# A new order of work at the layer-norm boundaries of a two-layer decoder trunk, and one modulation chunk moved

**Profile.** How to read it: one execution, slowest core, us unless ns; L and a number is a source line. 1 busy time by engine, 2 the same in 40 slices (tenths; PEclk the granted TensorE clock), 3 DMA queues, 4 the chain that set the end, 5 groups by cost and what they waited for, 6 DMA issues and landing times.

```text
span 2609.7 us, 32462 instructions
## 1 busy us (share of the span) xinstructions
PE 2450.8 (94%) x12343; PEld 1948.8 (75%) x12343; DVE 1812.2 (69%) x2792; ACT 1042.6 (40%) x1217; POOL 35.3 (1%) x67
## 2 busy tenths in 40 slices
PE   5797779999999999999999999969999999999998
PEld 1485237887888888888878888848788888888886
DVE  7346967776778776877668876797677754555457
ACT  1343014454443443434453444454644434443442
POOL 0000000000000000000000000000000000000000
PEclk9799779999999999999999999779999999999999
DMA  9755978867988888888548888505588866656664
GB/s 340 293 193 191 367 279 281 290 212 231 307 277 298 285 282 276 287 287 269 193 156 274 283 280 276 171 17 197 159 297 283 274 192 189 191 187 194 192 212 151
DMA packets 310170, 627.32 MB, mean 240 GB/s; under 512 B 30240, under 2 KB 30656, under 8 KB 309760
## 3 DMA queue, kind: packets, MB, share of 16 engines
q1 hardware_dynamic: 305728, 611.35, 69.8%
q0 software_dynamic: 4288, 13.90, 1.8%
HBM read 623.05 MB, written 2.10 MB: 240 GB/s over the span
## 4 chain that ended last, share of the span: by engine, by line
PE 82%; DMA 7%; DVE 6%; ACT 2%; issue 2%; SPq 1%; DVEq 0%; ACTq 0%
PE psA L1725 38%; PE psB L1725 37%; DMA col_raw<-in_ada_w 5%; PE psM L1489 2%; PE psT L1458 1%; DVE w_lo L897 1%; DMA w_raw<-in_dsa_in_w 1%; ACT w_hi L642 1%; DMA w_raw<-in_ffn_w_in 1%; DVE score L1307 0%; PE psM L1473 0%; PE psT L1613 0%; DMA w_raw<-in_s_glu_w 0%; PE psM L1470 0%; DVE soft L1339 0%
## 5 line engine op out<-in xcount | busy, mean ns | idle before, releaser
L897 DVE TENSOR_TENSOR w_lo<-w_raw,w_hi 128x1024 fp32r<-128x1024 f32 x748 | 912.6, 1224 | 604.4 <-ACT w_hi L642 599.9
L642 ACT ACTIVATE w_hi<-w_raw 128x1024 fp32r<-128x1024 f32 x748 | 791.5, 1060 | 1129.4 <-PE psB L1725 503.9
L1725 PE MATMUL psA<-w_hi,hT_hi 128*128 128x512 f32 (+1 forms) x1168 | 460.9, 395 | 16.6 <-DVE w_lo L897 14.8
L1725 PE MATMUL psB<-w_hi,hT_hi 128*128 128x512 f32 x1152 | 455.9, 396 | 3.4 <-DVE w_lo L897 3.3
L1725 PE MATMUL psA<-w_hi,hT_lo 128*128 128x512 f32 (+1 forms) x1168 | 457.2, 391 | 0.0
L1725 PE MATMUL psA<-w_lo,hT_hi 128*128 128x512 f32 (+1 forms) x1168 | 457.0, 391 | 0.0
L1725 PE MATMUL psB<-w_hi,hT_lo 128*128 128x512 f32 x1152 | 449.3, 390 | 0.0
L1725 PE MATMUL psB<-w_lo,hT_hi 128*128 128x512 f32 x1152 | 449.0, 390 | 0.0
L914 DVE SCALAR_TENSOR_TENSOR ada_acc<-ada_raw,csil,ada_acc 128x512 f32<-128x512 f32 x420 | 314.0, 748 | 14.6
L1725 PEld LDWEIGHTS psA<-w_hi,hT_hi 128*128 128x128 f32 x1168 | 224.0, 192 | 64.5 <-DVE w_lo L897 18.7
L1725 PEld LDWEIGHTS psA<-w_hi,hT_lo 128*128 128x128 f32 x1168 | 224.1, 192 | 45.4
(11 more groups left out here) (349 smaller groups left out, 2174.1 us busy)
## 6 DMA issues: line engine op xcount, KB each, us to landing
w_raw<-in_ffn_w_in SPq DMA_DIRECT2D x352, 512.0 KB, 4.5
ada_raw<-in_ada_w SPq DMA_DIRECT2D x448, 256.0 KB, 5.0
w_raw<-in_ffn_w_out SPq DMA_DIRECT2D x176, 512.0 KB, 4.6
col_raw<-in_ada_w SPq DMA_DIRECT2D x160, 512.0 KB, 6.7
w_raw<-in_dsa_in_w SPq DMA_DIRECT2D x112, 512.0 KB, 4.8
w_raw<-in_s_glu_w SPq DMA_DIRECT2D x64, 512.0 KB, 5.2
w_raw<-in_s_in_w SPq DMA_DIRECT2D x32, 512.0 KB, 4.0
w_raw<-in_dsa_out_w SPq DMA_DIRECT2D x32, 512.0 KB, 5.2
```

Of the source, the lines that this page charges most:

```text
L642: nc.scalar.activation(high(u), w_raw[:, u % RING], ACT.Copy).then_inc(w_hi_ready, 1)
L897: V.tensor_tensor(low(u), w_raw[:, u % RING], high(u).bitcast(F32), ALU.subtract).then_inc(w_lo_ready, 1)
L1725: ins = MM(PS[s][:, t, 0:r.width], a_[:, kt, tok], b_[:, kk, 0:r.width], start=kt == 0 and m == 0, stop=k == r.units - 1 and kk == UK - 1 ...
```

**Old kernel.**

| what | value |
|---|---|
| median of 3 runs | 2610.26 us |
| the profiled execution: its own time, its span | 2611.36 us, 2609.7 us |
| TensorE busy | 2450.8 us, 94% |
| VectorE busy | 1812.2 us, 69% |
| ScalarE busy | 1042.6 us, 40% |
| DMA, mean over the span | 240 GB/s |
| subtraction `w_lo` (L897), 748 times | 1224 ns each, 912.6 us in all |
| split `w_hi` (L642), 748 times | 1060 ns each, 791.5 us in all |
| step of a modulation chunk (L914), 420 times | 748 ns each, 314.0 us in all |

**Task.**

```python
for i in range(DEPTH):                               # DEPTH = 2
    mod = c_act @ ada_w[i] + ada_b[i]                # the modulation, 6 x 2048 wide
    sh1, sc1, g1, sh2, sc2, g2 = split(mod, 6)
    h = x * (1.0 + sc1) + sh1
    y = s5_mixer(h, ...) if i % 2 == 0 else dsa_mixer(h, ...)
    x = layer_norm(ALPHA * x + (1.0 + g1) * y, ln_g[i, 0], ln_b[i, 0])
    h = x * (1.0 + sc2) + sh2
    x = layer_norm(ALPHA * x + (1.0 + g2) * swiglu(h, ffn_w_in[i], ffn_w_out[i]), ln_g[i, 1], ln_b[i, 1])
return x
```

**Modification.** Three things. The modulation chunks of layer 1 are renumbered: the last block of layer 0's output product takes chunk 17, the runs after it take one number more, and the attention's output projection takes none; the attention waits for 24 stored chunks and not 23. At the layer-norm boundaries ScalarE and VectorE do their work in a new order. TensorE transposes the last block of half 1 one unit earlier.

```diff
@@ runs
-                runs += [Run("rope", 4, dsa_in_w[0], (0, NB), layer=1, ada=[(1, 4, 17)], before="ln"),
-                         Run("v", 2, dsa_in_w[0], (2 * D, 2 * D + NB), layer=1, ada=[(0, 2, 20)]),
-                         Run("idx", 1, dsa_in_w[0], (3 * D, 3 * D + NB), layer=1, ada=[(0, 1, 22)]),
+                runs += [Run("rope", 4, dsa_in_w[0], (0, NB), layer=1, ada=[(1, 4, 18)], before="ln"),
+                         Run("v", 2, dsa_in_w[0], (2 * D, 2 * D + NB), layer=1, ada=[(0, 2, 21)]),
+                         Run("idx", 1, dsa_in_w[0], (3 * D, 3 * D + NB), layer=1, ada=[(0, 1, 23)]),
...
-                         Run("z", 2, dsa_out_w[0], (0, NB), layer=1, part=2, ada=[(0, 1, 23)], before="attention")]
+                         Run("z", 2, dsa_out_w[0], (0, NB), layer=1, part=2, before="attention")]
...
-                z_ada = [[[(0, 2, 6)], [(0, 2, 12)], []], [[(0, 1, 27)], [], []]][layer][part]
+                z_ada = [[[(0, 2, 6)], [(0, 2, 12)], [(0, 1, 17)]], [[(0, 1, 27)], [], []]][layer][part]
...
-        attn_out_chunks = 23
+        attn_out_chunks = 24
@@ ScalarE, across
                 half_h(new, 0, 2)
+                std(new.norm, 1)
                 hi_unit(u + 4)
                 half_h(new, 0, 3)
                 hi_unit(u + 5)
-                std(new.norm, 1)
+                half_h(new, 1, 0)
                 hi_unit(u + 6)
-                half_h(new, 1, 0)
-                half_h(new, 1, 1)
                 hi_unit(u + 7)
-                for g in range(2, 4):
+                for g in range(1, 4):
                     half_h(new, 1, g)
@@ VectorE, across
                 normalise(0, 2)
+                half_lo(new, 0, 0)
                 normalise(0, 3)
-                half_lo(new, 0, 0)
                 lo_unit(u + 1)
                 half_lo(new, 0, 1)
                 lo_unit(u + 2)
                 half_finish(r, new.norm, 1)
+                half_lo(new, 0, 2)
                 lo_unit(u + 3)
-                half_lo(new, 0, 2)
-                lo_unit(u + 4)
                 moments(new.norm, 1)
                 normalise(1, 0)
                 half_lo(new, 0, 3)
+                lo_unit(u + 4)
+                normalise(1, 1)
                 lo_unit(u + 5)
-                normalise(1, 1)
+                normalise(1, 2)
+                normalise(1, 3)
+                half_lo(new, 1, 0)
                 lo_unit(u + 6)
-                half_lo(new, 1, 0)
-                normalise(1, 2)
                 lo_unit(u + 7)
-                normalise(1, 3)
-                half_lo(new, 1, 1)
-                for g in range(2, 4):
+                for g in range(1, 4):
                     half_lo(new, 1, g)
@@ TensorE, across
-                        if t == 1 and k == 2:
+                        if t == 1 and k == 1:
                             half_turn(new, 1, 3)
```

**After the run.** Run time went up by 1.1%.

The changed kernel takes 2639.48 us (2637.78 to 2639.82), the kernel before 2609.67 us: a ratio of 1.0114 with a 95% interval of 1.0097 to 1.0132, some 30 us slower. The profiled execution of the changed kernel took 2637.47 us; its span is 2635.8 us.

What follows compares the result with a forecast made beforehand. The prediction took TensorE as the bound at the layer-norm boundaries. 9 us for three boundaries plus 1 us for the chunk, less half a microsecond per boundary, gave 2618.5 us, between 2611 and 2625; slower 0.72.

Steps and rivals of the forecast that it cites:

- 9 us for the three layer-norm boundaries: At the three layer-norm boundaries together: the new order of work makes the kernel 9 us slower.
- 1 us for the moved modulation chunk: In the 12-unit block that receives the chunk: buffers hide most of VectorE's extra work, leaving 1 us lost.
- VectorE's 20.5 us of work against 19 us of TensorE's work: In the chunk's new block: seven subtractions of 1.22 us and 16 pieces of 0.75 us, within 19 us of TensorE work.
- ScalarE idle 3.4 us: At a boundary: ScalarE, done at 1335.9, idles 3.4 us until the second half's square root, which ends near 1339.35.
- the fifth unit's subtraction late: At a boundary: the fifth subtraction ends about 1344.3; TensorE, free at about 1340.1, idles some 4 us.
- the eighth unit ending 1.5 us later: At a boundary: the sixth-to-eighth units end near 1353.7 us, against 1352.2 before.
- the prediction's terms, from 1344.3 us on: At a boundary: fifth unit 1.4, transposes 0.35, h block 2.1, split 1.0, subtraction 1.2 us.
- 3 us a boundary: Per layer-norm boundary: 1.5 us later end, plus some 1.2 us per idle stretch that lowers the clock, taken as 3 us.
- The 1.5 us that the prediction took off again: Where weights are streamed after the boundaries: half a microsecond per boundary may come back.
- The prediction's strongest rival: At all three boundaries: the root does not hold ScalarE up, 2.64 us waits go, 12 us won, 2598 us; faster given 0.1.
- The chunk's old place: Attention output projection: TensorE is busy 83.00 of 83.00 us, so taking the chunk out wins nothing.
- the price that the prediction put on an idle stretch: At the boundaries: some 1.2 us more for each TensorE idle stretch that lowers the granted clock.

**Why the prediction went wrong.**

The prediction was slower, 2618.5 us, with 9 us for the three layer-norm boundaries and 1 us for the moved modulation chunk. The measured time is 2639.48 us. The mechanism at the boundaries was seen rightly; the chunk cost 20.4 us and not 1 us, and it is the main cause.

- **The moved chunk: the step that failed.** The prediction set VectorE's 20.5 us of work against 19 us of TensorE's work and let the buffers hide the difference, for 1 us. With the chunk alone moved the kernel took 2630.39 us, 20.4 us more than the 2609.97 before. Throughput was not the question: in the changed kernel the block that took the chunk lasted 57.17 us, from its first matmul to the next block's, against 33.87 before, and VectorE was busy 31.55 us of it. The cost is a circular wait between the queue of loads and VectorE, whose programs both run in order. The sixteen pieces of a chunk pass through eight buffers. In this block of 12 units they are packed into seven units, two or three to each, where a block of 16 units spreads them over eleven. VectorE's program sums the first pieces, loaded with the second unit of the block, only behind its subtraction of the fifth (pieces queued from 1248.55 us on were summed from 1268.02). The ninth piece is the first to want a used buffer. In a block of 16 units it is queued with the seventh unit, two units behind the one whose subtraction it depends on; here it is queued with that fifth unit itself. So the queue stops, the next weight load waits behind the piece, and the next pieces then depend on that very load. Each unit then takes a full trip of about 8 us (load 4.4 us, split 1.06, subtraction 1.1, chunk step 0.76, issue of a chunk load 0.33), where TensorE needs one every 2.7 us. TensorE stood 13.86 us for the low part of the SwiGLU's last block, which VectorE had behind these steps, and its next matmuls took 0.63 us each, 0.39 before the wait.
- **What shows it.** With the same chunk in the same block, and only its loads placed two weight units later in the queue, that block fell to 36.83 us and the kernel to 2610.73 us, a ratio to before of 1.0006 (0.9997 to 1.0015). Bytes, pieces and VectorE's work were the same, and the loads ran at 249 GB/s where the changed kernel had 155. So the order in the queue made the loss, not the amount of work.
- **The boundaries: the mechanism as forecast, the size a little low.** The prediction had ScalarE idle 3.4 us at the second half's square root, which now stands ahead of the fifth unit's split; the trace has 3.17. It had the fifth unit's subtraction late and the eighth unit ending 1.5 us later in spite of its shorter wait; in layer 1's boundary that unit started 1.9 us later, counted from the boundary's start. (On the old trace's times the prediction's terms, from 1344.3 us on, add up to 1350.35 us for that start; with the 2.7 us that the unit took before they give an end at about 1353.0, not the 1353.7 it names.) It gave 3 us a boundary. With the new order alone the kernel took 2621.06 us, 11.1 more than before, 3.7 a boundary. With the root put back in its old place and the rest of the order kept it took 2612.93 us, so the root's place is 8.1 of the 11.1 us. The 1.5 us that the prediction took off again, half a microsecond a boundary won later, did not show: with the order alone the boundaries grew by 11.6 us in the profile and the kernel by 11.1.
- **What was to be won did not come.** The change was to shorten TensorE's wait at the eighth weight unit of a boundary. In the changed kernel this wait went from 2.64 to 1.73 us in one boundary and stayed at 2.64 in the other two. A wait at the sixth unit, about 1.0 us, went; a wait at the fifth appeared: 3.81, 2.53 and 3.80 us. The prediction's strongest rival, that a root which holds nothing up would win 12 us, does not come true with the root put back either: the eighth unit still waited 2.64, 2.63 and 2.64 us, and the kernel was 3.0 us slower than before.
- **The chunk's old place: right.** In the attention's output projection TensorE was full before, and without the chunk a stretch of 84.57 us took 84.55.
- **The range.** It ran to 2625 us, since the chunk's price came only from a comparison of busy times. The trace before had a warning: in the block that was to take the chunk, the queue of loads waited 13 times, 32.6 us in all, and only for weight subtractions, so it was already running ahead as far as these let it. Asking there what a chunk load would wait for would have opened the range.

**What to carry to other kernels.**

When a second stream of loads is put into a queue that runs in order, count the buffers against how far the queue runs ahead, not only the bytes and the busy time: a load that waits for a buffer holds back every load behind it, and the wait becomes circular if the freeing step stands behind one of those. Issue the loads with the short ring as late as their user allows. On an engine that feeds another, a step with late inputs (here a 0.2 us square root) belongs behind the work whose inputs are already there.

**What the runs showed of the hardware.**

The granted clock does not answer to equal waits in the same way in each execution. TensorE waited the same 2.63 us at the eighth unit of the last boundary in the kernel before and with the chunk alone moved, where this boundary's order is the same, after the same products and a like wait (1.01 and 1.02 us) at the sixth unit. Before, its next matmuls took 0.63 us each and the boundary 36.29 us at a mean granted clock of 0.95; with the chunk alone they took 0.50 us and less and the boundary 34.65 us at 1.00 (the windows view, before and then with the chunk alone):

```profile
1849.87:1886.16 36.29, 32.65 (x148) 26.18 (x147) 21.40 (x31) 25.76 (x51) 0.00 (x0) 0.95 0.41 117
```

```profile
1868.82:1903.47 34.65, 30.99 (x148) 25.01 (x147) 21.41 (x30) 25.74 (x51) 0.00 (x0) 1.00 0.42 123
```

So the price that the prediction put on an idle stretch, some 1.2 us, is one that comes or does not come. Single boundaries differ by 1 to 3 us with no change in their program (the first took 36.74 us before, 35.44 with the chunk alone moved and 38.27 with its loads two units later); the timed runs decide. In the changed kernel's boundary of layer 1, after a wait of 2.26 us, the slow matmuls start 0.43 us apart (1362.21, 1362.64), the fast ones 0.23 us (1367.41, 1367.64). The Trainium skill, "TensorE: Matmul & The Clock Gate", in the section "Wait — 56ns, not 53.3ns?", gives 426.7 ns from start to start for 512 columns at 1.2 GHz; the trace's 0.43 us agrees, so the slow stretch ran at the lower of the two levels, 1.2 GHz.
